# Decay exponents of an SSD scan: rows spread by DMA and masked by VectorE, in place of TensorE products

## The chip, the cores and the metric

The kernel runs on one core of a Trainium2 chip. The metric is device time in microseconds (us) of one execution, median over runs. TensorE (PE; its weight loads are PEld), VectorE (DVE), ScalarE (ACT), GpSimd (POOL) and SyncE (SP) run their own instruction streams and meet at semaphores. DMA transfers here are issued by SP, ACT and POOL.

## The reference, cut to what matters

One inference step of a two-layer trunk over 640 tokens (128 of a prompt, 512 of a sample), model width 1024. Layer 0 is an mLSTM and retention mixer, layer 1 a bidirectional Mamba-2 SSD mixer; behind each stands a PEER expert mixer. The change touches the SSD scan alone:

```python
def step(h, inp):
    xc, bc, cc, dtc, ac = inp
    acum = jnp.cumsum(ac, axis=1)
    seg = jnp.where(causal[None, :, :, None, None], acum[:, :, None] - acum[:, None], -jnp.inf)
    s = jnp.einsum('btgn,bsgn->btsg', cc, bc)[..., None] * jnp.exp(seg) * dtc[:, None]
    y = jnp.einsum('btsgj,bsgjp->btgjp', s, xc) + jnp.exp(acum)[..., None] * jnp.einsum('btgn,bgjpn->btgjp', cc, h)
    a_end = acum[:, -1]
    w = jnp.exp(a_end[:, None] - acum) * dtc
    h_new = jnp.exp(a_end)[..., None, None] * h + jnp.einsum('bsgj,bsgjp,bsgn->bgjpn', w, xc, bc)
    return h_new, y
```

There are 4 groups (g) of 8 heads (j) of width 64 (p), state size 128 (n), and two directions, each with its own decay. The kernel works with chunks of 128 tokens, five in all.

## The kernel before, in words

Order of the stages: modulation, layer 0, its PEER mixer, the SSD layer (`odd`), its PEER mixer. All order is written out by hand in one instruction stream per engine; there is no scheduler. Every `done` on PE adds one to the semaphore `products`, and `at[label]` is the count that others wait for.

In `odd`, PE first computes the decay sums of all chunks: `av` holds the decay of each token, `tri` is a triangle of ones, and the products of L688 give `acum` per token (on partitions) and per direction and head. VectorE keeps its negative in `nac`. Then come the four groups, each in two parts.

*Convolution part.* Six blocks of input projection (L703 for the prompt's 128 columns, L706 for the sample's 512), ScalarE copies them into `cpad` (L1678, L1679), VectorE convolves into `cacc` (L1292, L1294), ScalarE applies SiLU into `sx` (which lies in `EP`) or `BC` (L1671, L1672), and PE transposes five of the six (L721). GpSimd then makes the skip term (L1869, five of them) and the weighted input `xw` (L1883).

*Scan part.* Five steps (i, or t), each one chunk, both directions d at once:

- `segment(t, d)` on PE writes the exponents of 8 heads into two banks of PSUM, banks 5 and 6 for direction 0, 0 and 1 for direction 1: a bf16 product of the mask with an identity (L751), and on top of it, head by head, the decay broadcast over 128 columns times the triangle (L753). So every partition s holds the row acum[t], with a large negative number where t may not see s. The segments of step i+1 are computed in step i.
- ScalarE takes exp of that with `nac` as its bias (L1688, 8 for each direction), into `EP`. It waits for the segment and for the intra product of the step before, which frees `EP`.
- VectorE scales `EP` by dt and by the scores C.B of the chunk (L1338, 16 instructions); the scores are PE's L759.
- PE multiplies with x, the intra product (L781): 16 products of 64 columns.
- `between(s, d)` carries the state: PE's inter product L735 (512 columns) and update product L741 (512 columns), VectorE's L1315 and L1317 for the output and L1326 and L1327 for the state. In step 0 there is no inter product, and L1323 copies the update out. In the last step there is no update. Direction 0 comes before VectorE's scalings, direction 1 behind them.
- VectorE adds the intra product into y (L1348).

An f32 product is recorded as two matmuls, so 16 products are 32 records.

Of the kernel before, what the change touches and what calls it, by code (L numbers as in the profile page):

```python
# [7 lines left out]
P = 128  # L8
# [57 lines left out]
def trunk(nc, a, o, upto):  # L66
# [16 lines left out]
    def sem(name):  # L83
# [20 lines left out]

    gdram = nc.dram_tensor("gate_rows", [DEPTH, 2, 2, D], f32, kind="Internal").ap()
    Ad = nc.dram_tensor("expert_acts", [NBLK, P, JB, T], f32, kind="Internal").ap()
    Gd = nc.dram_tensor("expert_gates", [NBLK, P, DEC // 16, JB, 16], f32, kind="Internal").ap()
# [69 lines left out]
    maskB = sb("maskB", [P, 2, P], bf16, scope=od)  # L177
    identB = sb("identB", [P, P], bf16, scope=od)
    brow = sb("brow", [P, 3, 2 * H_C], scope=od)
    cw = sb("cw", [P, 24, D_CONV + 1], scope=od)  # L180
    otmp = sb("otmp", [P, GC], scope=od)
    xw = sb("xw", [P, GC], scope=od)
    od.close()
    oz = ExitStack()
# [95 lines left out]
    odd_loaded, dt_abs, dt_sp, a_ready, ac_ready, seg_exp = (sem(n) for n in  # L280
        ("odd_loaded", "dt_abs", "dt_sp", "a_ready", "ac_ready", "seg_exp"))
    pad_filled, conv_done, act_done, tr_evac, oexp_ready, op_ready, skip_ready, y_intra = (sem(n) for n in
        ("pad_filled", "conv_done", "act_done", "tr_evac", "oexp_ready", "op_ready", "skip_ready", "y_intra"))
# [27 lines left out]
    NU = len(UNITS)  # L311

    seg_bank = [5, 0]

# [32 lines left out]
    with ctx, nc.Block() as block:  # L347
# [3 lines left out]
        def _(pe):  # L351
# [323 lines left out]
            def odd():  # L675
# [14 lines left out]
                done(last, ("acum",))  # L690
                pe.wait_ge(ac_ready, 1)
                for g in range(G_C):

                    for m in range(7):
                        q = g * 6 + m
                        if m < 6:
                            if m % 2 == 0:
                                w = take(a["w_xbc"][g, m // 2]).rearrange("p (k n) -> p k n", k=KD)
                            if q >= 2:
                                pe.wait_ge(pad_filled, q - 1)  # L700
                            b = 2 * (m % 2)
                            for k in range(KD):
                                nc.tensor.matmul(PS[:, b, 0:P], w[:, k, (m % 2) * P:(m % 2 + 1) * P], hT[:, k, 0:P],  # L703
                                                 start=(k == 0), stop=(k == KD - 1))
                            for k in range(KD):
                                last = nc.tensor.matmul(PS[:, b + 1, :], w[:, k, (m % 2) * P:(m % 2 + 1) * P], hT[:, k, P:T],  # L706
                                                        start=(k == 0), stop=(k == KD - 1))
                            done(last, ("xbc", g, m))
                            if m % 2 == 1:
                                release(("xbc", g, m))  # L710
                        mm = m - 1
                        if 0 <= mm < 5:
# [29 lines left out]

                    def segment(t, d):

                        n = g * NT + t
                        if n >= 1:
                            pe.wait_ge(oexp_ready, 2 * (n - 1) + d + 1)
                        for j in range(J_C):
                            bank = seg_bank[d] + j // 4
                            if j % 4 == 0:  # L750
                                nc.tensor.matmul(PS[:, bank, :].rearrange("p (a t) -> p a t", a=4), identB[:],  # L751
                                                 maskB[:, d, :].unsqueeze(1).broadcast_to([P, 4, P]), start=True, stop=False)
                            last = nc.tensor.matmul(PS[:, bank, (j % 4) * P:(j % 4 + 1) * P],  # L753
                                                    av[:, t, d, g * J_C + j:g * J_C + j + 1].broadcast_to([P, P]),
                                                    tri[:, d, :], start=False, stop=(j % 4 == 3))
                        done(last, ("seg", g, t, d))

                    def scores(t):
# [5 lines left out]

                    pe.wait_ge(hst_loaded, 16 * (g + 1))
                    segment(0, 0)
                    segment(0, 1)
                    scores(0)
                    for i in range(NT):
                        n = g * NT + i  # L770
                        between(i, 0)
                        if i < NT - 1:
                            segment(i + 1, 0)
                            segment(i + 1, 1)
                        between(i, 1)
# [60 lines left out]
        def _(ve):  # L836
# [421 lines left out]
            def odd():  # L1258
# [23 lines left out]
                for g in range(G_C):  # L1282
# [23 lines left out]
                    def between(s, d):  # L1306
# [11 lines left out]
                        if s < NT - 1:  # L1318
# [5 lines left out]
                            else:  # L1324
                                hv = hst[:, d, :].rearrange("p (j c) -> p j c", j=J_C)
                                link(V.tensor_tensor(hv, hv, bc(dcy[:, t, d, hs], P_C), ALU.mult))  # L1326
                                V.tensor_tensor(hst[:, d, :], hst[:, d, :], PS[:, 3, :], ALU.add).then_inc(upd_done, 1)  # L1327

                    ve.wait_ge(tr_evac, g * 5 + 5)
                    ve.wait_ge(skip_ready, g + 1)  # L1330
                    for t in range(NT):
# [3 lines left out]
                        for d in range(2):  # L1335
                            ve.wait_ge(oexp_ready, 2 * n + d + 1)
                            for j in range(J_C):
                                last = V.scalar_tensor_tensor(EP[:, d, j, :], EP[:, d, j, :], dtc[:, t, d, g * J_C + j:g * J_C + j + 1],  # L1338
                                                              PS[:, 4, 0:P], ALU.mult, ALU.mult)
                                if j < J_C - 1:  # L1340
                                    do(last)
                            last.then_inc(op_ready, 1)
                        between(t, 1)
                        yt = y[:, t, g * GC:(g + 1) * GC]
# [41 lines left out]
        def _(act):  # L1386
# [253 lines left out]
            def odd():  # L1640
# [12 lines left out]
                do(S.activation(fl(dcy), fl(dcy), ACT.Exp))  # L1653
                S.activation(fl(wup), fl(wup), ACT.Exp).then_inc(seg_exp, 1)
                for g in range(G_C):
                    if g:
# [3 lines left out]
                    for m in range(7):  # L1660
# [12 lines left out]
                        if m < 6:  # L1673
# [4 lines left out]
                            do(S.activation(cpad[:, q % 2, 2:2 + P], PS[:, 2 * (m % 2), 0:P], ACT.Copy))  # L1678
                            S.activation(cpad[:, q % 2, 4 + P:4 + T], PS[:, 2 * (m % 2) + 1, :], ACT.Copy).then_inc(pad_filled, 1)  # L1679
                    for t in range(NT):  # L1680
                        for d in range(2):
                            n = (g * NT + t) * 2 + d

                            act.wait_ge(products, at["seg", g, t, d])
                            if t:
                                act.wait_ge(products, at["intra", g, t - 1])
                            for j in range(J_C):
                                last = S.activation(EP[:, d, j, :], PS[:, seg_bank[d] + j // 4, (j % 4) * P:(j % 4 + 1) * P], ACT.Exp,  # L1688
                                                    bias=nac[:, t, d, g * J_C + j:g * J_C + j + 1])
                                if j < J_C - 1:  # L1690
                                    do(last)
                            last.then_inc(oexp_ready, 1)
# [47 lines left out]
        def _(pool):  # L1740
# [111 lines left out]
            def odd():  # L1852
# [5 lines left out]
                for d in range(2):  # L1858
                    do(one_sided(EP[:, d, 0, :], EP[:, d, 0, :], d, NEG))
                do(G.tensor_copy(identB[:], ident[:]))  # L1860
                settle()
                do(G.tensor_copy(maskB[:], EP[:, :, 0, :]))
                do(one_sided(tri[:, 0, :], ones[:], 0, 0.0))
                one_sided(tri[:, 1, :], ones[:], 1, 0.0).then_inc(od_consts, 1)
                for g in range(G_C):
                    pool.wait_ge(tr_evac, g * 5 + 5)
# [218 lines left out]
```

## Time and profile before

| | us |
|---|---|
| median of 3 runs | 5470.12 |
| lowest, highest | 5468.81, 5480.71 |
| the profiled execution | 5478.42 |
| its span | 5476.7 |
| scan parts: one steady step | 12.7 |
| PE busy in the span | 5146.4 |
| DVE, ACT, POOL busy | 2764.4, 1416.8, 1495.3 |

The SSD layer begins near 2640 us; the convolution part of its first group starts at 2701.5, the scan part of its last ends at 3228. Columns of a timeline are start, time, engine, line, operation and tiles; in brackets stands how long the engine had been idle and what ended that. The mean granted clock of TensorE over the span is 0.96 of full speed: 1.00 is 2.4 GHz, 0.50 is 1.2 GHz, and no other level occurs within this kernel.

### The profile page before, as it was taken

The page shows a single profiled execution, that of the slowest core. Times are in us where ns is not written, and L with a number is a line of the kernel's source. Part 1 is how long each engine was busy: PE and PEld are TensorE (multiplying, and loading weights), DVE is VectorE, ACT ScalarE, POOL GpSimd, SP SyncE. Part 2 cuts the span into 40 slices and gives each one's busy share as a digit, 9 for nine tenths or more (in the row PEclk, how much of TensorE's full clock was granted, in tenths as well). Part 3 has the DMA queues.
Part 4 walks back from the last instruction along what each step waited for, and adds up shares of the span by engine and source line. Part 5 has one row for each costly group of instructions (what it writes and reads, how often), then busy time and mean ns, then how long its engine had stood idle before and what let it go on. Part 6 is the DMA issues. An engine that isn't in the chain of part 4 may idle for free.

```text
span 5476.7 us, 70249 instructions
## 1 busy us (share of the span) xinstructions
PE 5146.4 (94%) x30167; PEld 4571.0 (83%) x30167; DVE 2764.4 (50%) x4785; ACT 1416.8 (26%) x1532; POOL 1495.3 (27%) x839
## 2 busy tenths in 40 slices
PE   5999779999999989999799999899999999999997
PEld 3767679999999978888566678889999999878886
DVE  2162668914434056666455541389524342266666
ACT  0110022223444222222222222112234443222222
POOL 0020222332222265542011110123322222465431
PEclk7969999999999999999799999999999999999999
DMA  7141022334444478886210011112334444588873
GB/s 292 63 166 58 20 77 82 121 118 154 154 157 158 164 258 304 303 303 249 84 39 32 31 47 43 47 62 108 123 130 156 155 161 148 198 314 300 296 295 135
DMA packets 295262, 835.85 MB, mean 153 GB/s; under 512 B 23922, under 2 KB 157298, under 8 KB 242726
## 3 DMA queue, kind: packets, MB, share of 16 engines
q1 hardware_dynamic: 91680, 520.91, 25.8%
q10 hardware_dynamic: 158216, 176.07, 9.3%
q0 software_dynamic: 45056, 134.38, 7.1%
q8 instruction: 238, 3.90, 0.3%
q14 instruction: 72, 0.59, 0.0%
HBM read 674.40 MB, written 156.80 MB: 152 GB/s over the span
## 4 chain that ended last, share of the span: by engine, by line
PE 89%; DVE 5%; POOL 2%; ACT 1%; issue 1%; DMA 1%; SPq 0%; DVEq 0%; ACTq 0%; POOLq 0%
PE PS L584 20%; PE PS L585 20%; PE PS L586 20%; PE PS L635 4%; PE PS L706 3%; PE PS L429 3%; PE PS L819 3%; PE PS L797 3%; PE PS L489 3%; PE PS L781 2%; POOL A L1837 1%; PE PS L576 1%; DVE EP L1338 1%; DMA ring<-in_w_mod 1%; PE PS L703 1%
## 5 line engine op out<-in xcount | busy, mean ns | idle before, releaser
L584 PE MATMUL PS<-hH,wH 128*128 128x320 f32 x4608 | 1439.5, 312 | 29.5 <-DVE hL L1106 28.4
L585 PE MATMUL PS<-hL,wH 128*128 128x320 f32 x4608 | 1425.5, 309 | 0.0
L586 PE MATMUL PS<-hH,wL 128*128 128x320 f32 x4608 | 1425.3, 309 | 0.0
L1826 POOL TENSOR_TENSOR wL<-raw,wH 128x2048 fp32r<-128x2048 f32 x144 | 667.9, 4639 | 1660.8 <-ACT wH L1560 1660.8
L584 PEld LDWEIGHTS PS<-hH,wH 128*128 128x128 f32 x4608 | 867.0, 188 | 30.7 <-issue 29.2
L585 PEld LDWEIGHTS PS<-hL,wH 128*128 128x128 f32 x4608 | 867.0, 188 | 0.0
L586 PEld LDWEIGHTS PS<-hH,wL 128*128 128x128 f32 x4608 | 866.2, 188 | 0.0
L1560 ACT ACTIVATE wH<-raw 128x2048 fp32r<-128x2048 f32 x272 | 520.3, 1914 | 1111.9 <-PE PS L586 1052.4
L586 PE MATMUL PS<-wH,WL 128*128 128x512 f32 x2048 | 803.7, 392 | 0.0
L1213 DVE TENSOR_TENSOR wL<-raw,wH 128x2048 fp32r<-128x2048 f32 x128 | 293.3, 2292 | 461.4 <-ACT wH L1560 461.4
L1845 POOL DMA_INDIRECT ubuf<-in_v,idxV x256 | 352.3, 1376 | 579.7 <-DVE acc L1225 536.2
L1190 DVE TENSOR_TENSOR wide<-PS,hkT 128x1024 f32<-128x1024 f32 x128 | 156.7, 1224 | 640.6 <-PE PS L635 640.5
L1598 ACT ACTIVATE abuf<-PS 128x640 f32<-128x640 f32 x256 | 180.3, 704 | 1148.4 <-PE PS L586 1148.4
L586 PEld LDWEIGHTS PS<-wH,WL 128*128 128x128 f32 x2048 | 386.5, 189 | 86.6
L584 PE MATMUL PS<-wH,wideR 128*128 128x512 f32 x1024 | 407.8, 398 | 29.5 <-DVE wL L1213 27.9
L585 PE MATMUL PS<-wL,wideR 128*128 128x512 f32 x1024 | 405.7, 396 | 0.0
L585 PE MATMUL PS<-wL,WH 128*128 128x512 f32 x1024 | 398.6, 389 | 0.0
L584 PE MATMUL PS<-wH,WH 128*128 128x512 f32 x1024 | 398.4, 389 | 0.0
L1225 DVE SCALAR_TENSOR_TENSOR acc<-ubuf,A,acc 128x1024 f32<-128x1024 f32 x254 | 325.5, 1282 | 45.8 <-DMA ubuf<-in_v,idxV 32.4
L1837 POOL DMA_INDIRECT A<-expert_acts,idxA x256 | 298.8, 1167 | 143.7 <-issue 77.4
L1611 ACT ACTIVATE wide<-PS 128x1024 f32<-128x1024 f32 x128 | 254.8, 1990 | 138.3 <-PE PS L635 138.3
L584 PEld LDWEIGHTS PS<-wH,wideR 128*128 128x128 f32 x1024 | 194.6, 190 | 75.4 <-DVE wL L1213 29.6
(331 smaller groups left out, 6566.4 us busy)
## 6 DMA issues: line engine op xcount, KB each, us to landing
raw<-in_u SPq DMA_DIRECT2D x128, 1024.0 KB, 4.8
raw<-in_v SPq DMA_DIRECT2D x128, 1024.0 KB, 4.9
expert_acts<-abuf ACTq DMA_DIRECT2D x128, 640.0 KB, 2.9
expert_gates<-wide ACTq DMA_DIRECT2D x64, 1024.0 KB, 5.1
wide<-expert_acts SPq DMA_DIRECT2D x64, 1024.0 KB, 5.8
ring<-in_w_mod SPq DMA_DIRECT2D x48, 1024.0 KB, 9.0
wide<-expert_gates SPq DMA_DIRECT2D x16, 2048.0 KB, 11.7
gb<-expert_gates SPq DMA_DIRECT2D x16, 2048.0 KB, 12.1
```

The lines of the kernel that those rows point to most:

```text
L584: nc.tensor.matmul(out, lhsH, rhsH, start=start, stop=False)
L585: nc.tensor.matmul(out, lhsH, rhsL, start=False, stop=False)
L586: return nc.tensor.matmul(out, lhsL, rhsH, start=False, stop=stop)
L635: last = nc.tensor.matmul(PS[:, 4 + tk // 4, (tk % 4) * P:(tk % 4 + 1) * P], hots_[:, q % 2, 0, tk, :], hots_[:, q % 2, 1, tk, :], start=T ...
L1213: V.tensor_tensor(wL[:, n % NSPLIT, :], raw[:, n % NRAW, :], wH[:, n % NSPLIT, :].bitcast(f32), ALU.subtract).then_inc(lo_v, 1)
L1225: V.scalar_tensor_tensor(acc0[:], ubuf[:, k % NGAT, :], A0[:, k:k + 1], acc0[:], ALU.mult, ALU.add).then_inc(acc_done, 1)
L1560: S.activation(wH[:, n % NSPLIT, :], raw[:, n % NRAW, :], ACT.Copy).then_inc(hi_ready, 1)
L1598: S.activation(abuf[:, pr % 2, half, :].rearrange("p (a t) -> p a t", a=2), PS[:, 2 * half:2 * half + 2, 0:HT], ACT.Gelu).then_inc(act_gel ...
L1611: S.activation(gst[:, s, :, (q % 2) * 8:(q % 2 + 1) * 8].rearrange("p i t -> p t i"), PS[:, 4:6, :].rearrange("p b (t i) -> p (b t) i", i= ...
L1826: G.tensor_tensor(wL[:, n % NSPLIT, :], raw[:, n % NRAW, :], wH[:, n % NSPLIT, :].bitcast(f32), ALU.subtract).then_inc(lo_u, 1)
L1837: G.indirect_dma_start(A0[:, k:k + 1], None, in_=acts, in_offset=bass.IndirectOffsetOnAxis(ap=idxA[:, k:k + 1], axis=0)).then_inc(a0_full[ ...
L1845: G.indirect_dma_start(ubuf[:, k % NGAT, :], None, in_=vrows, in_offset=bass.IndirectOffsetOnAxis(ap=idxV[:, k:k + 1], axis=0)).then_inc(g ...
```

## The change

The decay sums are turned once: five transposes of `nac` on PE, two copies with sign changed on ScalarE, and two stores into a DRAM tensor `scan_rows` of 64 rows (direction, head) of 640 numbers. In every step ScalarE issues four loads, two for each direction, which read 4 rows of 128 numbers each and write them to all 128 partitions; they land in the buffers that the convolution part used, `cacc` for direction 0 and `cpad` for direction 1. VectorE adds the mask in place, one instruction for each direction, and ScalarE's exponentials read SBUF instead of PSUM. `segment` and the bf16 identity are gone.

```diff
+    segd = nc.dram_tensor("scan_rows", [2 * H_C, T], f32, kind="Internal").ap()
-    identB = sb("identB", [P, P], bf16, scope=od)
+    seg_in = [cacc[:].rearrange("p a t -> p (a t)")[:, 0:J_C * P].rearrange("p (a n) -> p a n", a=2), cpad[:, :, 4 + P:4 + T]]
@@ PE
                 pe.wait_ge(ac_ready, 1)
+                for t in range(NT):
+                    last = nc.tensor.transpose(PS[0:2 * H_C, 6 + t // 4, (t % 4) * P:(t % 4 + 1) * P], nac[:, t].rearrange("p d h -> p (d h)"), ident[:])
+                done(last, ("rows",))
...
+                        if g == 0 and m == 2:
+                            pe.wait_ge(rows_out, 1)
...
-                    def segment(t, d):
-
-                        n = g * NT + t
-                        if n >= 1:
-                            pe.wait_ge(oexp_ready, 2 * (n - 1) + d + 1)
-                        for j in range(J_C):
...
-                        done(last, ("seg", g, t, d))
...
-                    segment(0, 0)
-                    segment(0, 1)
                     scores(0)
                     for i in range(NT):
                         n = g * NT + i
                         between(i, 0)
-                        if i < NT - 1:
-                            segment(i + 1, 0)
-                            segment(i + 1, 1)
                         between(i, 1)
@@ DVE
+                    def mask_rows(t):
+
+                        for d in range(2):
+                            ve.wait_ge(seg_full[d], 32 * (g * NT + t + 1))
+                            rows_ = seg_in[d].rearrange("p a (j t) -> p a j t", t=P)
+                            V.tensor_tensor(rows_, rows_, maskB[:, d, :].unsqueeze(1).unsqueeze(1).broadcast_to([P, 2, 4, P]), ALU.add).then_inc(seg_masked, 1)
+
                     ve.wait_ge(tr_evac, g * 5 + 5)
+                    mask_rows(0)
+                    ve.wait_ge(seg_stored, 32)
                     ve.wait_ge(skip_ready, g + 1)
...
                             last.then_inc(op_ready, 1)
+                        if t < NT - 1:
+                            mask_rows(t + 1)
                         between(t, 1)
@@ ACT
+                act.wait_ge(products, at["rows",])
+                do(S.activation(otmp[0:2 * H_C, :], PS[0:2 * H_C, 6, :], ACT.Copy, scale=-1.0))
+                S.activation(xw[0:2 * H_C, 0:P], PS[0:2 * H_C, 7, 0:P], ACT.Copy, scale=-1.0).then_inc(rows_out, 1)
+                act.wait_ge(rows_out, 1)
+                settle()
+                act.dma_start(segd[:, 0:4 * P], otmp[0:2 * H_C, :]).then_inc(seg_stored, 16)
+                act.dma_start(segd[:, 4 * P:T], xw[0:2 * H_C, 0:P]).then_inc(seg_stored, 16)
+
+                def load_scan_rows(g, t):
+
+                    for d in range(2):
+                        h = d * H_C + g * J_C
+                        for a_ in range(2):
+                            act.dma_start(seg_in[d][:, a_, :].rearrange("p (j t) -> p j t", t=P),
+                                          segd[h + 4 * a_:h + 4 * a_ + 4, t * P:(t + 1) * P].partition_broadcast(P)).then_inc(seg_full[d], 16)
...
+                    if g == 0:
+                        act.wait_ge(seg_stored, 32)
+                    act.wait_ge(act_done, 6 * (g + 1))
+                    load_scan_rows(g, 0)
                     for t in range(NT):
+                        if t:
+                            act.wait_ge(oexp_ready, (g * NT + t) * 2)
+                            load_scan_rows(g, t)
                         for d in range(2):
                             n = (g * NT + t) * 2 + d
-                            act.wait_ge(products, at["seg", g, t, d])
+                            act.wait_ge(seg_masked, n + 1)
                             if t:
                                 act.wait_ge(products, at["intra", g, t - 1])
                             for j in range(J_C):
-                                last = S.activation(EP[:, d, j, :], PS[:, seg_bank[d] + j // 4, (j % 4) * P:(j % 4 + 1) * P], ACT.Exp,
+                                last = S.activation(EP[:, d, j, :], seg_in[d][:, j // 4, (j % 4) * P:(j % 4 + 1) * P], ACT.Exp,
                                                     bias=nac[:, t, d, g * J_C + j:g * J_C + j + 1])
@@ POOL
-                do(G.tensor_copy(identB[:], ident[:]))
...
+                pool.wait_ge(seg_stored, 32)
```

PE's row in a steady step before, from the inter and update products of direction 0 to the intra product (L735 and L741 are `between`, L751 and L753 the segments, L781 the intra product):

```order
L735 MATMUL PS<-hst,BC 128x512
L741 MATMUL PS<-xw,Btok 128x512
L751 MATMUL PS<-maskB,identB 128x512
L753 MATMUL PS<-tri,av 128x128 x4
L751 MATMUL PS<-maskB,identB 128x512
L753 MATMUL PS<-tri,av 128x128 x4
L751 MATMUL PS<-maskB,identB 128x512
L753 MATMUL PS<-tri,av 128x128 x4
L751 MATMUL PS<-maskB,identB 128x512
L753 MATMUL PS<-tri,av 128x128 x4
L735 MATMUL PS<-hst,BC 128x512
L741 MATMUL PS<-xw,Btok 128x512
```

The same place now, with the scores in front and the intra product behind it (the lines have new numbers: L750 the scores, L741 inter, L747 update, L767 intra):

```order
L750 MATMUL PS<-BC 128x128
L741 MATMUL PS<-hst,BC 128x512
L747 MATMUL PS<-xw,Btok 128x512
L741 MATMUL PS<-hst,BC 128x512
L747 MATMUL PS<-xw,Btok 128x512
L767 MATMUL PS<-xs,EP 128x64 x16
```

Four 512-column bf16 products and sixteen f32 products of 128 columns have gone from between the two directions.

VectorE's row now, from the scalings of a step to the scalings of the next (L1333 the scalings, L1320 the mask, L1301 to L1313 `between`, L1345 the intra product's sum; before, the same without the two rows of L1320):

```order
L1333 SCALAR_TENSOR_TENSOR EP<-EP,dtc,PS 128x128 x16
L1320 TENSOR_TENSOR cacc<-cacc,maskB 128x1024
L1320 TENSOR_TENSOR cpad<-cpad,maskB 128x2x512
L1301 TENSOR_TENSOR otmp<-PS,win 128x512
L1303 TENSOR_TENSOR wide<-wide,otmp 128x512
L1312 TENSOR_TENSOR hst<-hst,dcy 128x512
L1313 TENSOR_TENSOR hst<-hst,PS 128x512
L1345 TENSOR_TENSOR wide<-wide,PS 128x512
```

The two adds stand behind the scalings of step t and in front of direction 1's state work.

ScalarE's row now, at the start of a scan part (L1684 the last convolution output, L1665 the loads, L1707 the exponentials):

```order
L1684 ACTIVATE BC<-cacc,cw 128x512
L1665 DMA cacc<-scan_rows 128x4x128 x2
L1665 DMA cpad<-scan_rows 128x4x128 x2
L1707 ACT_TABLE_LOAD
L1707 ACTIVATE EP<-cacc,nac 128x128 x8
L1707 ACTIVATE EP<-cpad,nac 128x128 x8
L1665 DMA cacc<-scan_rows 128x4x128 x2
L1665 DMA cpad<-scan_rows 128x4x128 x2
```

The loads of a step stand behind the exponentials of the step before; before, 80 exponentials of a group stood in a row.

## Rows read from the trace of the kernel before

**Rows 1.** The page, busy us (share of the span) and instructions

```profile
PE 5146.4 (94%) x30167; PEld 4571.0 (83%) x30167; DVE 2764.4 (50%) x4785; ACT 1416.8 (26%) x1532; POOL 1495.3 (27%) x839
```

**Rows 2.** Chain that ended last, 2640 to 3240 us, shares by line

```profile
by line: PE PS L706 27.8%; PE PS L781 14.5%; DVE EP L1338 10.9%; PE PS L703 8.4%; PE PS L753 5.7%; DVE hst L1326 2.9%; PE PS L680 2.9%; DVE cacc L1294 2.4%; PE PS L735 2.3%; issue 2.2%; DVE otmp L1315 1.9%; PE PS L797 1.8%; DVE wide L1317 1
```

**Rows 3.** Timeline of one steady step of the second group

```profile
2911.72 4.28 ACT L1688 ACTIVATE EP<-PS,nac 128x128 f32<-128x128 f32 x16 [7.85 <-PE PS L781]
...
2912.80 0.69 DVE L1315 TENSOR_TENSOR otmp<-PS,win 128x512 f32<-128x512 f32 x1 [0.45 <-PE PS L735]
...
2914.13 1.53 DVE L1326 TENSOR_TENSOR hst<-hst,dcy 128x512 f32<-128x512 f32 x1
...
2916.30 4.21 DVE L1338 SCALAR_TENSOR_TENSOR EP<-EP,dtc,PS 128x128 f32<-128x128 f32 x16
...
2920.57 3.79 PE L781 MATMUL PS<-xs,EP 128*128 128x64 f32 x32 [0.25 <-DVE EP L1338]
...
2921.91 0.68 DVE L1326 TENSOR_TENSOR hst<-hst,dcy 128x512 f32<-128x512 f32 x1
```

**Rows 4.** Timeline, start of the second group's scan part

```profile
2895.00 0.71 ACT L1672 ACTIVATE BC<-cacc,cw 128x512 f32<-128x512 f32 x1
...
2895.54 5.04 POOL L1869 TENSOR_TENSOR wide<-xs,brow 128x512 f32<-128x512 f32 x5 [85.36 <-DVE Btok L1305]
...
2900.54 1.04 POOL L1883 TENSOR_TENSOR xw<-xs,wup 128x512 f32<-128x512 f32 x1
...
2902.96 0.69 DVE L1323 COPY hout<-PS 128x512 f32<-128x512 f32 x1 [7.51 <-PE PS L741]
...
2907.88 3.74 PE L781 MATMUL PS<-xs,EP 128*128 128x64 f32 x32
```

**Rows 5.** Stages of that group: window, its us, PE busy (records), granted clock, DMA share, GB/s

```profile
2895.70:2898.50 2.80, 2.74 (x11) 0.50 0.03 6
2898.50:2908.00 9.50, 9.50 (x71) 1.00 0.00 1
2908.00:2920.60 12.60, 11.97 (x80) 1.00 0.01 2
...
2946.00:2956.60 10.60, 6.05 (x38) 1.00 0.28 97
2956.60:2964.40 7.80, 7.09 (x32) 0.50 0.01 5
2964.40:2970.20 5.80, 5.73 (x19) 0.50 0.00 0
2970.20:2976.00 5.80, 5.80 (x15) 1.00 0.00 0
```

**Rows 6.** The same chain: last L781 of each group; the fourth step's in the second

```profile
2826.20 6.58 PE PS L781 x32
...
2946.04 3.79 PE PS L781 x32
...
2956.60 7.11 PE PS L781 x32
...
3089.13 6.67 PE PS L781 x32
...
3221.11 7.10 PE PS L781 x32
```

**Rows 7.** Five transposes in the timeline

```profile
2889.42 0.71 PE L721 MATMUL PS<-ident,BC 128*128 128x128 f32 x5
```

**Rows 8.** The sums of 1024 elements: ns least, median, most, first and last start

```profile
L893 DVE TENSOR_TENSOR x<-x,ubuf x10: 1169/1172/1224, 2635.3 to 5469.6; 128x1024 f32<-128x1024 f32 x10
```

**Rows 9.** DMA issues: KB each, median us from issue to landing

```profile
expert_gates<-wide ACTq DMA_DIRECT2D x64, 1024.0 KB, 5.1
ring<-in_w_mod SPq DMA_DIRECT2D x48, 1024.0 KB, 9.0
...
hst<-in_h ACTq DMA_DIRECT2D x4, 512.0 KB, 3.6
```

More of the change, by code:

```diff
@@ L281, in trunk @@
         ("odd_loaded", "dt_abs", "dt_sp", "a_ready", "ac_ready", "seg_exp"))
+    rows_out, seg_stored, seg_masked = sem("rows_out"), sem("seg_stored"), sem("seg_masked")
+    seg_full = [sem("seg_full0"), sem("seg_full1")]
     pad_filled, conv_done, act_done, tr_evac, oexp_ready, op_ready, skip_ready, y_intra = (sem(n) for n in
@@ L311, in trunk @@
     NU = len(UNITS)
-    seg_bank = [5, 0]
     def tile_of(step, d):
@@ L741, in between @@
                             done(nc.tensor.matmul(PS[:, 3, :], Btok[:, t, :], xw[:, :], start=True, stop=True), ("upd", g, s, d))
-                    def segment(t, d):
-                        n = g * NT + t
-                        if n >= 1:
-                            pe.wait_ge(oexp_ready, 2 * (n - 1) + d + 1)
-                        for j in range(J_C):
[L749 to L755, printed above, removed]
-                        done(last, ("seg", g, t, d))
                     def scores(t):
```

## The prediction

> **What bounds the kernel now.** I read four views in this order: the page's busy times, the granted clock stage by stage, the chain of waits over the SSD layer, and the timeline of one group. The page's first row shows an array that is busy 94% of the span [rows 1]; whatever leaves the array could look like a gain. The chain over 2640 to 3240 us (the whole scan lies in it) gives the same hope: it puts 5.7% of 600 us, 34 us, on L753, the products that the change removes [rows 2]. But a share of a chain is a price only where nothing else would end as late. So look at one step of the scan in the timeline [rows 3]. The intra product (L781) of step 0 starts at 2907.88 and ends at 2911.62 [rows 4]; VectorE adds it, waits for the inter product and starts on it at 2912.80, does four elementwise products (one of them 1.53 us), then from 2916.30 the sixteen scalings, 4.21 us, and at 2920.57 the next L781 starts, which ends at 2924.36. One such step is 12.74 us. The array computes segments in the middle of it, while VectorE works; ScalarE starts its exponentials when L781 frees EP (2911.72, after 7.85 us of waiting for it), and not when a segment ends. A steady step is bounded by VectorE and by L781, and the segments lie in its shadow.
>
> The start of a group is no different [rows 4]: GpSimd needs 5.04 us for its skip products and 1.04 us more for the first weighted x, to 2901.58; the first update product waits for that, VectorE copies it at 2902.96 and then scales. What the array computes before that hides behind GpSimd.
>
> What the segments do give is activity. In the windows [rows 5] the granted clock is 1.00 (2.4 GHz) while they run, and the group starts at 0.50 (1.2 GHz) after a wait of the array; it is back at 1.00 some 2.8 us later, when nothing but segments has run. The last step of a group has no segments to prepare. There the array is busy 6.05 of 10.60 us, and the L781 behind it runs at 0.50, 7.09 us busy instead of 3.79. All four groups show it: 6.58, 7.11, 6.67 and 7.10 us [rows 6]. After the change every step has this pattern.
>
> **Part by part.** Per group, times from the end of ScalarE's last convolution output (2895.71 in the group shown).
>
> Head of the layer: five transposes of 128 columns. Five such took 0.71 us at 1.00 [rows 7]; at 0.50 I take twice that, 1.4 us (bounds 0.7 and 2.8), before the first convolution product. ScalarE's two evacuations and two stores stand beside that product, where ScalarE only waits for it; if that cover went they would cost once, and no more than the 3.6 us of a larger load [rows 9]. The removed cast on GpSimd is off every path: 0.
>
> Loading: the loads of step t+1 are issued after the exponentials of step t. 512 KB took 3.6 us to land, 1024 KB in 512-byte pieces 5.1 [rows 9]; four loads of 256 KB issued one after another I put at 4.0 us for direction 0 and 6.2 for direction 1. The other end is 9.0 us, loads that queued behind each other. A segment's wait is gone, and this is late next in a group's first step only. In a steady step the sixteen exponentials end 4.3 us after L781 [rows 3], the rows land by 10.5, and VectorE does not reach its second add before 10.5 either (below).
>
> Mask adds: 1024 elements a partition, two SBUF operands. The same size took 1.17 us [rows 8]: 1.2 each, 2.4 a step. The bound above comes from the 512-wide product of two SBUF operands that took 1.53 us beside GpSimd and 0.68 alone [rows 3]: 2.6 each. In VectorE's queue they stand behind step t's scalings and in front of the four products of direction 1, and whoever needs those waits too.
>
> First step. Before, L781 ended at 15.9. Now: rows at 4.0 and 6.2; adds beside GpSimd's skips, some 2.0 and 1.5, end at 6.0 and 7.7; exponentials 2.15 each, to 8.2 and 10.3. GpSimd is ready at 5.9; the update product at 0.50, VectorE's copy of 0.69 and waits bring 8.9; scalings to 13.1; L781 with no segment ahead of it runs at 0.50, 7.1 us, to 20.3. That is +4.4. Below: with the clock up and the rows early, GpSimd still sets the start, so 0.4. Above: rows at 12, L781 ends at 24.8, +8.9.
>
> Three steady steps, counted from the end of an L781. At 0.50 scores and inter product end at 2.2 instead of 1.14; VectorE's four products bring 5.0; scalings to 9.3; then L781. I take 6.5 us for it, just under the shortest of the four last products, because here the array has two more 512-column products and a shorter wait in front. End at 15.8, against 12.74: +3.06. VectorE meanwhile does the adds (to 11.7) and four products of some 0.7 (to 14.6), still before L781's end: the adds cost nothing behind a slow L781. Without the clock's fall they cost: 9.0 for scalings, 11.4, 14.2, 14.9, and 2.8 more to the next scalings, a step of 13.0, +0.3. Above: L781 at 7.1, +3.7, and +3 more if the rows land 12 us after their issue.
>
> Last step. The clock was down before too. Scores and inter at 0.50 start the scalings at 3.7 instead of about 2.5: L781 ends 15.05 after the one before it, against 13.88 (2949.83 to 2963.71) [rows 6]: +1.2; bounds 0 and 1.2.
>
> Sum: 1.4 + 4 x (4.4 + 3 x 3.06 + 1.2) = 60.5 us. The profiled execution took 5478.4 us, 1.7 around its span; it would become 5538.9. The median of the runs is 8.3 below it, so I predict 5470.1 + 60.5 = 5531 us. Bounds of the sum: 1.4 + 4 x (0.4 + 3 x 0.3) = 6.6, and 1.4 + 4 x (8.9 + 3 x 6.7 + 1.2) = 122.
>
> One rule to weigh. The row shows that L781, 7.1 us of nearly unbroken 64-column products, and the 128-column products behind it ran at 0.50 throughout, and that 1.00 came back under the 512-column ones [rows 5]. The Trainium skill (TensorE: Matmul & The Clock Gate, What's actually happening) says that the throttled clock is the default and that sustained matmul activity releases it. Read plainly, L781 itself would release it on the way; the row disagrees, and the measurement decides here. By the rule the sum would be that of the second rival below.
>
> **Rivals.**
> *The clock holds.* For it: in a steady step four 512-column products remain (two after L781, two during the scalings), and in 2908 to 2920.6 the record is 1.00 [rows 5]. Against: that stretch had segments. It gives +6.6: 5477 us, no change.
> *L781 recovers on its way.* The fall comes, but a product takes 5.4 us, midway. First step +2.7; a steady step is then VectorE's, 14.4 from L781 to L781, +1.7; last +0. Sum 1.4 + 4 x 7.8 = 33: 5503 us. Against it stand the four rows.
> *The rows are late.* One megabyte a step in 2048 pieces of 512 bytes, many of them the same DRAM rows. If direction 1 lands 12 us after issue, VectorE stands at its second add until 16.3 in a steady step, and everything behind it with it: the next scalings start at 23.9 instead of 20.8. That is +3 a steady step and +4.4 a first one, 54 more than forecast: 5585 us. For it: 1024 KB loads of 9.0 us exist [rows 9]; against: those queued behind others, and the DMA engines are idle in the scan (share 0.01 and less in the stretches with segments [rows 5]). It decides from about 8 us on.
> *Faster.* If L753's 34 us on the chain were all off the path: 5470.1 - 34 + 1.4 = 5438 us. It needs the first step's start to follow the segments, which GpSimd's 2901.58 excludes [rows 4], so it would need the skips to be hidden too.
>
> **Chances.** Forecast 0.66, L781 recovering 0.13, clock holding 0.09, late rows 0.08, faster 0.04. A measurement of this kernel tells about 0.2%, 11 us. Slower: 0.66 + 0.13 + 0.08 = 0.87; within 0.2%: 0.09; faster: 0.04. The range of 0.8 holds the forecast with its L781 between 5.8 and 7.1 and its loads up to 8 us, and most of the recovering case: 5492 to 5556 us.
>
> **What would show it.** Right: no PE rows on maskB or av inside the scan; L781's successor between 5.8 and 7.1 us in most of the 20 places; windows of a steady step with a mean granted clock well under 1.00; steps of 15 to 16.5 us; two mask adds a step of 1.1 to 1.3 us, with no idle time before them that a DMA ended except in first steps; loads that land in 3 to 6.5 us. Wrong: steps of 13 us at 1.00 (the clock held), or VectorE waiting for DMA in steady steps (late rows), or a first step that ends sooner than before. Outside the scan nothing but 1.4 us may move.

## The result, and the profile after

The changed kernel takes 5545.7 us (median of 4 runs, 5540.7 to 5553.7); the kernel before took 5469.5 on the same chip. The ratio is 1.0134, 95% interval 1.0122 to 1.0147: slower by 76 us, where 61 were forecast. The profiled span went from 5476.7 to 5551.9 us.

The page of the kernel after, busy us, share and instructions, answers to [rows 1]:

```profile
PE 5137.5 (93%) x29452; PEld 4545.5 (82%) x29452; DVE 2814.6 (51%) x4825; ACT 1426.5 (26%) x1534; POOL 1498.7 (27%) x838
```

The array has lost 715 instructions and only 9 us of busy time: what is left of them takes longer. The chain of waits over 2640 to 3320 us, start and us of each piece, says which (L767 is the intra product, L781 of [rows 2, 6]); between the lines shown stand others:

```profile
by line: PE PS L710 24.4%; PE PS L767 20.9%; DVE EP L1333 11.7%; PE PS L707 7.4%; PE PS L741 4.0%; DVE hst L1312 2.6%; PE PS L681 2.6%; issue 2.3%; PE PS L783 2.2%; DVE cacc L1280 2.1%; DVE otmp L1301 1.7%; POOL wide L1888 1.5%; ACT EP L170
...
2930.76 7.09 PE PS L767 x32
2947.90 7.09 PE PS L767 x32
2965.05 7.09 PE PS L767 x32
2982.19 7.09 PE PS L767 x32
2997.14 7.10 PE PS L767 x32
```

All 20 intra products take 7.09 us; before, 16 of them took 3.7 to 3.8. The segments' 5.7% have left the chain and the product has gone from 14.5% of 600 us to 20.9% of 680. Steady steps take 17.08 to 17.15 us, all twelve, against 12.73.

The first of the second group in the timeline, from VectorE's add of the mask (L1320) to the next product, to be held against [rows 3]; the last two lines are the same places one step later:

```profile
2933.59 1.23 DVE L1320 TENSOR_TENSOR cpad<-cpad,maskB 128x1024 f32<-128x1024 f32 x1 [0.66 <-DMA cpad<-scan_rows]
...
2937.88 0.69 DVE L1345 TENSOR_TENSOR wide<-wide,PS 128x512 f32<-128x512 f32 x1 [2.47 <-PE PS L767]
...
2940.12 0.69 DVE L1301 TENSOR_TENSOR otmp<-PS,win 128x512 f32<-128x512 f32 x1 [1.55 <-PE PS L741]
...
2941.11 1.33 POOL L1902 TENSOR_TENSOR xw<-xs,wup 128x512 f32<-128x512 f32 x1 [11.06 <-PE PS L747]
2941.46 1.53 DVE L1312 TENSOR_TENSOR hst<-hst,dcy 128x512 f32<-128x512 f32 x1
...
2943.63 4.21 DVE L1333 SCALAR_TENSOR_TENSOR EP<-EP,dtc,PS 128x128 f32<-128x128 f32 x16
...
2947.90 7.09 PE L767 MATMUL PS<-xs,EP 128*128 128x64 f32 x32 [2.94 <-DVE EP L1333]
...
2950.78 1.22 DVE L1320 TENSOR_TENSOR cpad<-cpad,maskB 128x1024 f32<-128x1024 f32 x1 [1.80 <-DMA cpad<-scan_rows]
...
2955.03 0.69 DVE L1345 TENSOR_TENSOR wide<-wide,PS 128x512 f32<-128x512 f32 x1 [0.37 <-PE PS L767]
```

VectorE is done with adds and direction 1 before the product ends, and waits 2.47 us for it. That is the longest of the 16 waits behind adds; one step later the second add has itself waited 1.80 us for its rows, and 0.37 us are left, the shortest. After the product come 2.27 us to the inter product's first result, four VectorE products, the scalings, and a new product behind an array that has stood idle. The windows of that step and the next product (us, PE busy, then after the other engines the granted clock, DMA share, GB/s) show what the clock does in it:

```profile
2930.76:2937.85 7.09, 7.09 (x33) 7.09 (x34) 3.05 (x3) 0.00 (x0) 0.00 (x0) 0.50 0.29 76
2937.85:2941.50 3.65, 3.18 (x6) 1.31 (x6) 2.03 (x4) 3.56 (x13) 0.39 (x1) 0.69 0.00 0
2941.50:2947.90 6.40, 2.22 (x5) 0.60 (x5) 6.37 (x20) 1.22 (x5) 1.98 (x2) 0.93 0.52 150
2947.90:2954.98 7.08, 7.08 (x33) 7.08 (x34) 4.89 (x6) 0.00 (x0) 0.00 (x0) 0.50 0.06 15
```

It is at 1.2 GHz through the whole product, mostly at 2.4 GHz (0.93) in the stretch in which the array is busy 2.22 of 6.40 us, and down again when the next product begins. Windows of half a microsecond, with the array's row alone, place the two changes:

```profile
2940.00:2940.50 0.50, 0.50 (x3) 0.87 0.00 0
...
2946.50:2947.00 0.50, 0.00 (x0) 0.96 0.54 157
2947.00:2947.50 0.50, 0.00 (x0) 0.50 0.69 202
```

The clock rises some 2.3 us behind the product's end, where little can use it, and falls 0.9 us before the next product. Ahead of the products of all twelve steady steps the fall lies 0.5 to 1.2 us before the start. The first step of the group, against [rows 4]:

```profile
2916.53 5.04 POOL L1888 TENSOR_TENSOR wide<-xs,brow 128x512 f32<-128x512 f32 x5 [90.47 <-DVE Btok L1291]
...
2921.05 1.60 DVE L1320 TENSOR_TENSOR cacc<-cacc,maskB 128x1024 f32<-128x1024 f32 x1 [4.60 <-DMA cacc<-scan_rows]
2921.53 2.02 POOL L1902 TENSOR_TENSOR xw<-xs,wup 128x512 f32<-128x512 f32 x1
...
2925.88 0.69 DVE L1309 COPY hout<-PS 128x512 f32<-128x512 f32 x1 [1.25 <-PE PS L747]
2926.49 4.21 DVE L1333 SCALAR_TENSOR_TENSOR EP<-EP,dtc,PS 128x128 f32<-128x128 f32 x16
```

GpSimd still sets the start, but its weighted x now takes 2.02 us beside VectorE's adds instead of 1.04, the copy behind it comes later, and the array's products there run at 1.2 GHz. The new operations themselves, the adds (ns least, median, most) with what ended VectorE's idle time before them, the loads, and the transposes at the head:

```profile
L1320 DVE TENSOR_TENSOR cacc<-cacc,maskB x20: 1215/1220/2028, 2771.0 to 3282.5; 128x1024 f32<-128x1024 f32 x20
L1320 DVE TENSOR_TENSOR cpad<-cpad,maskB x20: 1214/1226/1831, 2773.0 to 3284.0; 128x1024 f32<-128x1024 f32 x20
...
DMA cacc<-scan_rows: 26.0, 8
DMA cpad<-scan_rows: 9.3, 11
```

```profile
cacc<-scan_rows ACTq DMA_DIRECT2D x40, 256.0 KB, 3.6
cpad<-scan_rows ACTq DMA_DIRECT2D x40, 256.0 KB, 4.5
...
2702.27 1.27 PE L694 MATMUL PS<-ident,nac 128*64 128x128 f32 x5 [2.09 <-DVE otmp L1265]
```

### The profile page after: what moved, and what is told of

Its sections match the earlier page's. It is cut to its first block, busy times and chain, and to the rows that moved or that the text cites. A ratio compares the mean times of both kernels' runs of the same rounds, so it can differ in the third digit from the quotient of the medians.

```text
span 5551.9 us, 68949 instructions
## 1 busy us (share of the span) xinstructions
PE 5137.5 (93%) x29452; PEld 4545.5 (82%) x29452; DVE 2814.6 (51%) x4825; ACT 1426.5 (26%) x1534; POOL 1498.7 (27%) x838
## 3 DMA queue, kind: packets, MB, share of 16 engines
q10 hardware_dynamic: 200616, 197.21, 10.6%
## 4 chain that ended last, share of the span: by engine, by line
PE 88%; DVE 6%; POOL 2%; DMA 2%; ACT 1%; issue 1%; SPq 0%; ACTq 0%; DVEq 0%; POOLq 0%
PE PS L585 20%; PE PS L587 20%; PE PS L586 20%; PE PS L636 4%; PE PS L710 3%; PE PS L430 3%; PE PS L805 3%; PE PS L767 3%; PE PS L783 3%; PE PS L490 2%; POOL A L1856 1%; DVE EP L1333 1%; PE PS L577 1%; DMA ring<-in_w_mod 1%; PE PS L707 1%
```

## The experiments

Ten kernels, each beside the kernel before on the same chip (its median was 5470.5 to 5471.6; 9 and 10 ran on another chip than 1 to 8). The steady steps are those of one profiled execution each. The theory is the prediction's: the removed products held the array's clock, and its fall lengthens every step. The rivals: the new work, adds and loads, is what costs; or VectorE's collision with GpSimd.

| kernel | us | ratio to before, 95% interval | steady steps, mean us |
|---|---|---|---|
| before | 5470.8 | 1 | 12.73 |
| after | 5545.7 | 1.0134 (1.0122 to 1.0147) | 17.1 |
| 1: after, segments put back | 5496.6 | 1.0041 (1.0025 to 1.0056) | 13.9 |
| 2: before, segments taken out | 5537.7 | 1.0117 (1.0102 to 1.0133) | 16.1 |
| 3: after, no adds | 5527.7 | 1.0108 (1.0090 to 1.0125) | 16.0 |
| 4: before, waits filled | 5453.5 | 0.9966 (0.9952 to 0.9979) | 12.74 |
| 5: as 1, no adds | 5475.6 | 1.0003 (0.9994 to 1.0012) | 12.74 |
| 6: after, hst first | 5547.1 | 1.0131 (1.0116 to 1.0147) | 16.9 |
| 7: as 4, hst first | 5440.5 | 0.9937 (0.9923 to 0.9951) | 12.24 |
| 8: after, waits filled | 5478.6 | 1.0010 (1.0001 to 1.0019) | 13.6 |
| 9: after, filled in steps 0 to 3 | 5490.8 | 1.0037 (1.0024 to 1.0049) | 13.6 |
| 10: after, filled ahead of the scan | 5546.2 | 1.0135 (1.0119 to 1.0152) | 17.1 |

**1. The segments put back into the changed kernel, unread.**

```diff
...
+                    segment(0, 0)
+                    segment(0, 1)
                     scores(0)
...
+                        if i < NT - 1:
+                            segment(i + 1, 0)
+                            segment(i + 1, 1)
                         between(i, 1)
...
```

> The changed kernel with the segment products put back on TensorE in their old places, written to banks that nobody reads; loads, adds and exponentials from SBUF stay as changed. If the loss is the clock: L781's successor takes 3.8 us again, a steady step 13.0 to 13.4 us, first steps about 1 us more than before, 5475 to 5481 us in all. If the added loads and adds lie on the path: the products change nothing and it stays at 5530 to 5546 us.

49 of the 75 us come back although the array has more to do than before and nobody reads it. Ten of the twelve products of steady steps take 3.7 to 3.8 us, two still 4.65 and 5.12, and the last of each group 7.09. Windows of a product, the rest of the step, and the next product:

```profile
2917.63:2921.31 3.68, 3.68 (x34) 3.68 (x33) 2.93 (x3) 0.00 (x0) 1.54 (x1) 1.00 0.16 43
2921.31:2930.26 8.95, 8.35 (x47) 5.57 (x45) 8.34 (x21) 4.78 (x16) 1.42 (x1) 1.00 0.29 79
2930.26:2934.05 3.79, 3.79 (x34) 3.79 (x34) 3.18 (x3) 0.00 (x0) 1.04 (x1) 1.00 0.32 94
```

The theory's 5475 to 5481 was missed by 16 us, the rival's 5530 to 5546 by more: something else costs some 26 us once the clock is up.

**2. The segments taken out of the kernel before, nothing added.** The exponentials read what the banks hold, times zero, so the decay between positions is left out.

```diff
...
-                    segment(0, 0)
-                    segment(0, 1)
                     scores(0)
...
-                        if i < NT - 1:
-                            segment(i + 1, 0)
-                            segment(i + 1, 1)
                         between(i, 1)
...
```

> The kernel before without its segment products, and without loads or adds in their place: the exponentials read what the banks hold, times zero (the exponents are left out). If the loss is the clock: every intra product 7.1 us, steady steps 17.1 us, 5540 to 5546 us, as slow as the changed kernel though nothing was added. If the loads and adds cost the time: 5460 to 5470 us, at or under the kernel before.

Removal alone costs 67 us by the medians, with no load and no add in the kernel; from the start of the dt product (L680 in [rows 2]) to the end of the last intra product the two traces differ by 60. The theory's range began 2 us higher, the rival's ended 68 lower. The products of the second group take 5.7 to 7.1 us (chain of waits):

```profile
2922.35 7.09 PE PS L776 x32
2938.65 6.56 PE PS L776 x32
2954.79 5.72 PE PS L776 x32
```

**3. The changed kernel without the mask adds.** The exponentials read the rows times zero; the decay between positions is left out.

```diff
...
-                    mask_rows(0)
...
-                        if t < NT - 1:
-                            mask_rows(t + 1)
...
```

> The changed kernel without VectorE's mask adds (the exponentials wait for the loads and take their input times zero; the mask is left out). If the adds stand beside a slow intra product, as the clock theory has it: steady steps stay 17.1 us, first steps get about 1 us shorter since GpSimd is not slowed, 5538 to 5545 us. If the adds are on VectorE's path: 2.4 us a step less, 5505 to 5512 us.

18 us come back by the medians, 15 between the same two places of its trace and that of the kernel after; that lies between the two expectations. Steady steps are irregular, 14.9 to 17.2, as in 2: without adds some products begin while the clock is still up and are slow only in their second part (5.27 to 6.4 us). In the changed kernel none does. The windows of such a product, its first 2.7 us and the rest:

```profile
2929.78:2932.50 2.72, 2.72 (x20) 2.72 (x20) 2.53 (x4) 0.00 (x0) 0.00 (x0) 0.81 0.32 81
2932.50:2935.38 2.88, 2.88 (x15) 2.88 (x15) 0.00 (x0) 0.00 (x0) 0.00 (x0) 0.50 0.00 0
```

In the step shown the clock had risen 4.4 us behind the product before, not 2.3, and it fell 1.7 us into the next one. How the adds shift that, and so bring all twelve steps into the slow pattern though VectorE waits for the product behind them, is not settled.

**4. The kernel before, its two waits of the array per group filled with unread bf16 products of 512 columns:** 22 ahead of the scan part, 5 and 12 in the last step. (The wait that lets ScalarE go on behind the scan moved from the last inter product to the last intra product.)

```diff
+                    pe.wait_ge(pad_filled, g * 6 + 5)
+                    fill(22, 0)
                     pe.wait_ge(act_done, g * 6 + 6)
...
+                        if i == NT - 1:
+                            pe.wait_ge(upd_done, 8 * (g + 1))
+                            fill(5, 3)
                         between(i, 1)
+                        if i == NT - 1:
+                            fill(12, 3)
                         pe.wait_ge(op_ready, 2 * n + 2)
```

> The kernel before with bf16 products that nobody reads in two waits of the array: 22 between the convolution part and the scan part, and 5 and 12 in the last step of each group. If the clock follows the array's own work: the last L781 takes 3.8 us instead of 6.6 to 7.1, the first convolution block behind it 2 to 3 us less, 5445 to 5452 us, faster than both kernels. If the clock falls for another reason: 5469 us, no change.

17 us below the kernel before, 1.5 above the expectation's upper end of 5452, with nothing left out. Its last step and the product behind it, which stood at 7.11 us and 0.50 in [rows 5, 6]:

```profile
2937.30:2947.90 10.60, 9.72 (x55) 6.06 (x55) 8.82 (x24) 4.24 (x16) 0.00 (x0) 1.00 0.29 97
2947.90:2951.70 3.80, 3.79 (x32) 3.65 (x32) 1.24 (x2) 0.00 (x0) 0.00 (x0) 1.00 0.01 5
```

**5. Experiment 1 without the adds** (the edits of 1 and 3 together; the decay between positions is left out).

> The changed kernel with the removed segment products put back unread (as in the second-but-earlier experiment that gave 5496.6), and now without the 40 mask adds: the rows are loaded and read by ScalarE, multiplied by zero, so the decay between positions is left out. It asks what the remaining 26 us of that run are. Theory (the adds: with the clock up a step is bounded by VectorE, and 2.4 us of adds stand in its queue ahead of the direction-1 products): they go, 5470 to 5478 us, steady steps of 12.7 to 13.0. Rival (the loads, issued and awaited by ScalarE ahead of its exponentials): they stay, 5488 to 5497 us, with exponentials that start late.

The time of before, within 0.1%, and steady steps of 12.74 again. So of experiment 1's 26 us, 21 go with the adds (5496.6 - 5475.6), VectorE's waits for their rows among them, and what is left for loads, exponentials from SBUF and head is 4 by the medians, 2 by the ratio (between -3 and 7 by the interval). The rival that loads ahead of the exponentials cost the time falls.

**6. VectorE's hst times dcy ahead of the two products on the inter result, in the changed kernel.**

```diff
+                            if s < NT - 1:
+                                hv = hst[:, d, :].rearrange("p (j c) -> p j c", j=J_C)
+                                do(V.tensor_tensor(hv, hv, bc(dcy[:, t, d, hs], P_C), ALU.mult))
                             link(V.tensor_tensor(otmp[:].rearrange("p (j c) -> p j c", j=J_C), PS[:, 2, :].rearrange("p (j c) -> p j c", j=J_C),
...
-                                hv = hst[:, d, :].rearrange("p (j c) -> p j c", j=J_C)
-                                link(V.tensor_tensor(hv, hv, bc(dcy[:, t, d, hs], P_C), ALU.mult))
```

> The changed kernel with one edit on VectorE: the decay of the state (hst times dcy, 1.46 to 1.53 us beside GpSimd's weighted x) goes ahead of the two products on the inter result, so that it is over before GpSimd starts. Theory (this collision is part of the steady step's 17.1 us): the product takes 0.7 us, each of 12 steady steps ends 0.6 to 0.8 us sooner, 5536 to 5539 us. Rival (the collision moves to the next product, or GpSimd starts as early): no change, 5545 us.

No change: the rival. The product takes 0.69 us, and the sum next in the queue takes the blow (timeline, against the 1.53 of L1312 above):

```profile
2934.13 0.69 DVE L1303 TENSOR_TENSOR hst<-hst,dcy 128x512 f32<-128x512 f32 x1 [1.55 <-PE PS L741]
...
2935.22 1.04 POOL L1903 TENSOR_TENSOR xw<-xs,wup 128x512 f32<-128x512 f32 x1 [11.14 <-PE PS L747]
2935.46 1.34 DVE L1306 TENSOR_TENSOR wide<-wide,otmp 128x512 f32<-128x512 f32 x1
```

Steps fall by 0.1 to 0.3 us in its trace, below what the runs can tell.

**7. The same edit on experiment 4.**

> The kernel before with unread 16-bit products in the array's two waits per group (the run that gave 5453.5) and the same edit on VectorE, hst times dcy first. Theory: the 1.53 us product falls to 0.7 in 12 steady steps that VectorE bounds, -0.8 each: 5443 to 5446 us. Rival: the gain is taken by GpSimd's weighted x or by the array: 5453.

5440.5 us, 13 below experiment 4 and some 30 below the kernel before: the fastest of all, with nothing left out. Steps of 12.24 us, 0.5 less each, which is 6 us for 12 steps. The two profiled executions differ by 10.6 us: 5.4 between the dt product and the last intra product, 1.4 ahead of that and 3.8 behind it. So only 5 to 6 us of the 13 are shown to be the edit's; where the others come from, outside the scan, is open. The sum beside GpSimd takes 1.17 us here, against 1.53 for the product that it spared:

```profile
2901.74 0.69 DVE L1330 TENSOR_TENSOR hst<-hst,dcy 128x512 f32<-128x512 f32 x1 [0.45 <-PE PS L743]
...
2903.06 1.17 DVE L1333 TENSOR_TENSOR wide<-wide,otmp 128x512 f32<-128x512 f32 x1
```

**8. The changed kernel with every wait of the array in the scan filled.** To the places of experiment 4 come the steps (ScalarE's wait is moved as there, in 9 and 10 too):

```diff
                         between(i, 0)
+                        fill(4, 5)
                         between(i, 1)
+                        fill(14, 5)
                         pe.wait_ge(op_ready, 2 * n + 2)
```

> The changed kernel with unread 16-bit 512-column products in every wait of the array in the scan: 22 ahead of a group's scan, 4 and 14 in a steady step, 5 and 12 in the last. What the change costs with the clock up throughout. Filling the two waits alone gave the kernel before 17 us. By the prediction's working for a held clock (+0.4 a first step, +0.3 a steady one) it ends at 5470.8 - 17 + 6.6 = 5460 us, steady steps of 13.0. By the run with segments put back (steady mean 13.9) it ends at 5475 to 5482, steady steps of 13.7 to 14. If the array's clock is not what the change lost, it stays above 5530.

67 us come back, to the time that experiment 1 let expect, and every intra product takes 3.7 to 3.8 us. Beside experiment 4, which fills the waits too, the change costs some 25 us with the clock up (24 by the ratios, 29 between the same two places of the traces), about four times the 6.6 of my working. A steady step in its timeline:

```profile
2926.17 1.23 DVE L1335 TENSOR_TENSOR cpad<-cpad,maskB 128x1024 f32<-128x1024 f32 x1 [0.57 <-DMA cpad<-scan_rows]
...
2929.97 0.68 DVE L1360 TENSOR_TENSOR wide<-wide,PS 128x512 f32<-128x512 f32 x1
...
2931.89 1.53 DVE L1327 TENSOR_TENSOR hst<-hst,dcy 128x512 f32<-128x512 f32 x1
...
2934.06 4.22 DVE L1348 SCALAR_TENSOR_TENSOR EP<-EP,dtc,PS 128x128 f32<-128x128 f32 x16
...
2938.33 3.79 PE L782 MATMUL PS<-xs,EP 128*128 128x64 f32 x32
```

The product before ended at 2927.98, and VectorE takes it up at 2929.97, without idle time in between: adds and direction 1 stand in front. The step is VectorE's, and its waits for rows now lie on the path: of the second and third steady steps, the three behind adds that found their rows there take 13.15 to 13.24 us, the five behind adds that waited 0.3 to 2.0 us for rows take 13.55 to 14.88.

**9 and 10. Where the activity has to be.** In 9 the filling of 8 stands in steps 0 to 3 only, in 10 only the 22 products ahead of the scan.

```diff
 # 9
+                        if i < NT - 1:
+                            fill(4, 5)
                         between(i, 1)
+                        if i < NT - 1:
+                            fill(14, 5)
 # 10
+                    fill(22, 0)
                     pe.wait_ge(act_done, g * 6 + 6)
```

> The changed kernel with the unread products only in steps 0 to 3 of each group (4 and 14 a step), none ahead of a group's scan and none in its last step. If each step's own waits let the clock fall, the 12 steady steps go to 13.6 us as with every wait filled, and only first and last steps keep their loss: 5545.7 - 42 = about 5504 us or a little less (the first product, filled ahead, can be fast too: to 5492). If the fall is inherited from the group's start, the steps stay at 16 to 17 us: above 5530.

> The changed kernel with 22 unread products ahead of each group's scan only, none in its steps. If each step's own waits let the clock fall, the first step ends 3 to 4 us sooner and the steady steps go back to 17 us: 5528 to 5540 us. If the state of the group's start carries on (a fast first product leads to fast next ones), most products take 3.8 us and the time comes down to 5490 to 5505.

9 comes to 5490.8, just below its range: products of steps 0 to 3 at 3.7 to 3.8 us, the last at 7.09. 10 gains nothing, less than either expectation. The windows of its second group tell why: the filling, the scores, a wait for GpSimd, the rest of step 0, the product.

```profile
2898.07:2903.00 4.93, 4.91 (x24) 2.06 (x21) 4.34 (x6) 0.62 (x2) 0.00 (x0) 1.00 0.61 213
...
2904.40:2910.70 6.30, 0.00 (x0) 0.00 (x0) 2.37 (x2) 2.19 (x5) 6.26 (x6) 0.67 0.60 166
2910.72:2917.87 7.15, 4.15 (x4) 1.00 (x4) 5.85 (x18) 3.86 (x14) 2.08 (x2) 0.50 0.20 57
2917.87:2924.96 7.09, 7.09 (x33) 7.09 (x34) 3.05 (x3) 0.00 (x0) 0.00 (x0) 0.50 0.33 93
```

The segments had filled just this wait of 6.30 us: the filling ends before it, and the first product is slow again, so what a fast first product would lead to is not seen here. 9 answers it from the other side: behind four fast steps the unfilled last one has its slow product in all four groups, as the kernel before had. A step's own waits decide.

## Why the prediction was right, and where it was not

**The mechanism stands.** Removing the products costs 67 us with nothing in their place (2); putting activity back undoes 49 (1), 55 (9) or 67 (8). The kernel after minus the kernel before is 75 us with the clock left alone and 25 with every wait filled in both (8 less 4): so 50 us go with the clock, and 25 are the new work with the clock up. The split depends on the order: on top of the removal (2) the new work adds only 8 by the medians and 16 by the traces.

**The term that was mis-sized is the steady step:** +3.06 forecast, +4.38 measured (52.6 us for 12 instead of 36.7). Steps of 17.1 us also lie above the 15 to 16.5 that it named as a sign of being right. The other terms, at the ends of the products in the two traces: head +0.4 for 1.4 (the transposes took 1.27 us, and the clock was up sooner for the first convolution block), first steps with the convolution parts ahead of them +17.4 in all for 17.6, last steps +5.2 for 4.8. With 0.8 us by which the execution after was already late ahead of the layer, these give 76.4 at the last product. Two numbers of the steady step were off:

- The product at 6.5. It takes 7.09 in all twelve. I let two 512-column products and a shorter wait in front bring some of the clock back; it does come back, in the stretch at 0.93, and is gone when the product starts. +0.6.
- VectorE's four products from 2.2 to 5.0, that is 0.7 each. From the product's end to the scalings' start the trace has 5.78 us, because hst times dcy takes 1.53 beside GpSimd. [Rows 3] had shown that 1.53, in the kernel before. I used it only as a bound for the adds. +0.8. Experiment 6 shows that in the changed kernel it can't be had back by order alone.

**"The adds cost nothing behind a slow L781"** is refuted as a price. VectorE does wait for the product behind them, 0.37 to 2.47 us, as forecast, but leaving them out brings 18 us (3). They also slow GpSimd's weighted x to 2.02 us in a first step, which then ends 21.1 us after the last convolution output (20.3 forecast, 20.2 without adds).

**The rival of a held clock** would have come to the wrong time. Its 5477 is 6.6 above the kernel before; experiment 8, which holds the clock under every intra product, is some 25 above experiment 4. The rival took a steady step at +0.3; experiment 8 has +0.85 (13.58), of which +0.4 remain where VectorE finds its rows there. It took a first step at +0.4, with GpSimd setting the start; from the last convolution output experiment 8 needs 17.9 to 19.4 us where experiment 4 needs 15.9, with the weighted x at 2.02 us beside an add and the update product behind it at 1.2 GHz (2.08 us) in the second group's. It left out what the adds do to GpSimd, and up to 2.0 us in which VectorE waits for the rows.

**Late rows** did not decide: loads landed in 3.6 and 4.5 us (median), against 4.0 and 6.2 assumed. I had written that VectorE waiting for a DMA in a steady step would be a sign of them; it does wait there, up to 1.80 us for the second add, but in the shadow of the slow product, by 0.37 us in the tightest step. With the clock up the shadow is gone, and the waits count (8).

**The rule weighed.** The product never sees the clock return: 7.09 us at 0.50 in all 20 places. The Trainium skill (TensorE: Matmul & The Clock Gate, What's actually happening) says that activity releases the throttle. I wrote that the row disagrees; the changed kernel's trace does not settle it, since the clock is released, to 0.69 and 0.93, in the two stretches behind the product, and no run here shows what brought it back. It comes too late for the product.

## What to carry over

Work of an engine that hides behind another is not free to remove when it is the array's: before taking products out of a wait, look at the granted clock of a product that ends a wait without them (here the last of each group, down to 0.50), and where it falls, fill the wait with unread products; that also gains where the waits were there all along (17 us in the kernel before). Price a VectorE operation by the row in which it runs beside GpSimd, not by the one in which it runs alone. New work on an engine that waits for another is hidden only as long as that other stays slow.

## What the runs showed of the hardware

- The granted clock does not go with the array's busy share inside a step: 0.50 under 7.09 us of unbroken 64-column products, 0.93 in a stretch of 6.40 us behind them in which the array is busy 2.22, 0.50 again under the next (the changed kernel); and it can fall under a busy array, 1.7 us into a product (experiment 3). An unread bf16 product of 512 columns takes 0.22 us at 2.4 GHz (22 in 4.91 us, experiment 10).
- VectorE with two SBUF operands and GpSimd slow each other, and the cost moves to whoever stands there: hst times dcy 0.69 to 1.53 us, the sum of wide and otmp 0.69 to 1.34, the 1024-wide add 1.22 to 2.03, GpSimd's weighted x 1.04 to 2.02. The product that reads PSUM (otmp) stays at 0.67 to 0.69 in every trace looked at, and also where it runs beside GpSimd: 0.68 at 2920.44 in the kernel before, with the weighted x from 2920.40 to 2921.44. The Trainium skill (GPSIMD Engine Reference, Specifications) says that GpSimd's SBUF interface is shared with VectorE's, with contention when the VectorE instruction has two SBUF inputs; the traces agree.
